# Value products of two head slots issued in turns, in both column halves of TensorE

**Profiler page.** The page is one execution under the profiler, slowest core; times in us unless marked ns, Lnnn a source line. Parts: engine busy times, 40 slices in busy tenths (PEclk is TensorE's granted clock), DMA queues, the critical chain, the costliest instruction groups (busy, mean ns, idle before and its releaser), DMA issues.

```text
span 1207.2 us, 12264 instructions
## 1 busy us (share of the span) xinstructions
PE 1102.5 (91%) x5040; PEld 510.7 (42%) x5040; DVE 291.7 (24%) x386; ACT 233.3 (19%) x291; POOL 30.8 (3%) x38
## 2 busy tenths in 40 slices
PE   5999999999999999898989999898999898989877
PEld 5987787733333333333332323232323232323235
DVE  4454575511121111111111111111112020202025
ACT  4554644221020110101010101010102010101033
POOL 2400000000000000000000000000000000000001
PEclk8999999999999999999999999999999999999999
DMA  9952247789999999999999999999999999999971
GB/s 298 313 219 97 104 148 262 291 359 427 428 428 427 430 428 426 431 428 427 430 428 427 431 428 427 431 428 427 431 428 427 431 428 427 431 427 427 429 327 53
DMA packets 37300, 449.46 MB, mean 372 GB/s; under 512 B 4191, under 2 KB 7931, under 8 KB 10556
## 3 DMA queue, kind: packets, MB, share of 16 engines
q1 hardware_dynamic: 35536, 444.10, 88.2%
q0 software_dynamic: 784, 2.65, 0.7%
q10 hardware_dynamic: 956, 2.36, 0.7%
HBM read 448.03 MB, written 1.07 MB: 372 GB/s over the span
## 4 chain that ended last, share of the span: by engine, by line
PE 54%; DMA 35%; DVE 8%; issue 2%; ACT 1%; DVEq 0%; SPq 0%; POOLq 0%; POOL 0%; ACTq 0%
DMA ring<-in_w_moe 34%; PE ps L1272 29%; PE ps L1000 6%; PE ps L1002 5%; PE ps L1001 5%; DVE work L943 2%; DVE work L939 2%; DVE work L938 1%; PE ps L1321 1%; PE ps L1244 1%; PE ps L1299 1%; DVE stage L947 1%; PE ps L1072 1%; PE ps L1095 1%; DMA ring<-in_w_in 1%
## 5 line engine op out<-in xcount | busy, mean ns | idle before, releaser
L1272 PE MATMUL ps<-ring,xt 128*64 128x512 f32 x2048 | 453.3, 595 | 47.8 <-DMA ring<-in_w_moe 47.7
L1272 PEld LDWEIGHTS ps<-ring,xt 128*64 128x64 f32 x2048 | 141.7, 137 | 352.2 <-issue 263.0
L1272 PE MATMUL ps<-ring,stage 128*64 128x512 f32 x1024 | 224.1, 595 | 0.0
L1272 PEld LDWEIGHTS ps<-ring,stage 128*64 128x64 f32 x1024 | 72.2, 137 | 145.0 <-issue 145.0
L938 DVE TENSOR_SCALAR work<-ps 128x512 f32<-128x512 f32 x32 | 22.0, 688 | 457.4 <-PE ps L1272 457.4
L622 ACT ACTIVATE work<-work 128x512 f32<-128x512 f32 x32 | 20.2, 630 | 579.0 <-DVE work L938 579.0
L952 DVE TENSOR_TENSOR h<-h,ps 128x1024 f32<-128x1024 f32 x32 | 39.1, 1221 | 326.2 <-PE ps L1321 326.2
L704 DVE TENSOR_TENSOR w_lo<-ring,w_hi 128x2048 fp32r<-128x2048 f32 x31 | 74.0, 2389 | 56.2 <-ACT w_hi L453 56.2
L1000 PE MATMUL ps<-w_hi,x_hi 128*128 128x512 f32 (+1 forms) x192 | 75.3, 392 | 3.7 <-ACT x_hi L568 3.2
L1321 PE MATMUL ps<-stage,late 128*128 128x512 f32 x128 | 58.7, 601 | 18.8 <-issue 17.6
L1001 PE MATMUL ps<-w_hi,x_lo 128*128 128x512 f32 (+1 forms) x192 | 73.9, 385 | 0.0
(11 more groups left out here) (176 smaller groups left out, 745.9 us busy)
## 6 DMA issues: line engine op xcount, KB each, us to landing
ring<-in_w_moe SPq DMA_DIRECT2D x192, 2048.0 KB, 31.5
ring<-in_w_in SPq DMA_DIRECT2D x10, 2048.0 KB, 8.1
ring<-in_w_out SPq DMA_DIRECT2D x2, 2048.0 KB, 7.8
ring<-in_w_ple_gate SPq DMA_DIRECT2D x2, 2048.0 KB, 35.4
ring<-in_w_in SPq DMA_DIRECT2D x3, 1024.0 KB, 9.4
ring<-in_w_gmlp_out SPq DMA_DIRECT2D x1, 2048.0 KB, 7.8
ring<-by_dist SPq DMA_DIRECT2D x1, 1536.0 KB, 12.8
h<-in_x SPq DMA_DIRECT2D x2, 512.0 KB, 4.8
```

Source lines behind the costliest of these rows:

```text
L1272: last = eng.matmul(o[r, :], x[:, r], w[:, e, cw, n0:n0 + BLKN], start=False, stop=stop, skip_group_check=True)
```

**Starting point.**

| what | before |
|---|---|
| median of the runs | 1209.1 us |
| profiled execution | 1209.05 us, span 1207.2 us |
| TensorE busy over the span | 1102.5 us (91%) |
| window 60 to 85 us: TensorE busy, DMA share | 25.00 of 25.00 us, 0.55 |
| window 85 to 150 us: TensorE busy, DMA share | 65.00 of 65.00 us, 0.30 |
| window 300 to 1150 us: TensorE busy, DMA share | 776.72 of 850.00 us, 1.01 |
| granted clock in 60 to 200 us | 1.00 |
| value products (L1095), 72 instructions | 9.6 us busy |
| logits (L1072), 48 instructions | 9.9 us busy (3.7 and 6.2) |
| transposes of the weights (L1084), 36 instructions | 5.6 us busy |

**Reference program.**

```python
logits = jnp.einsum('bnqrhe,bnkrhe->bnrhqk', qb, kk) * (E ** -0.5) + bias
w = jnp.exp(logits - m); den = jnp.sum(w, axis=-1)
num = jnp.einsum('bnrhqk,bnkrhe->bnqrhe', w, vv)
lse = m + jnp.log(den); out = num / den
alpha = jax.nn.softmax(jnp.stack(lses, axis=2), axis=2)   # over the 3 groups
att = jnp.sum(alpha[..., None] * outs, axis=2)
```

**Modification.** Units are counted so that two neighbours are an even and an odd slot of the same block: (slot 0, block 0), (1, 0), (0, 1), (1, 1), (2, 0), (3, 0), (2, 1), (3, 1). The value products of both are issued together after the second one's weights are copied, one product of the even slot and one of the odd slot in turns; `probT` has two buffers for that. The logits of a pair of block 0 are issued together and in turns as well, into banks 3 and 4; those of block 1 are issued unit by unit. The load of `pT`, which shares SBUF with the second buffer, waits for the last value products, and on that queue it now stands behind two square roots of the MLP's normalisation.

```diff
@@ -134,7 +134,7 @@
     qkT = scratch[:, 3072:6144].rearrange("p (c t) -> p c t", c=12)
     vsb = scratch[:, 6144:7680].rearrange("p (b n) -> p b n", b=TB)
     prob = stage[:, 0:1536].rearrange("p (b g s) -> p b g s", b=2, g=GROUPS)
-    probT = stage[:, 1536:2304]
+    probT = stage[:, 1536:3072].rearrange("p (q n) -> p q n", q=2)
     gain_moe = emb[:, 0, :]
     gain_final = work[:, 0:D]
     pT = stage[:, 2560:3072].rearrange("p (c t) -> p c t", c=2)
@@ -286,7 +286,13 @@
 
     def unit(u):
 
-        return u // TB, u % TB, u % TB + 1
+        return u // 4 * 2 + u % 2, u // 2 % TB, u // 2 % TB + 1
+
+    def scored(u):
+
+        if unit(u)[1]:
+            return bank(3, 2)[:, 0:3 * T].rearrange("p (g s) -> p g s", g=GROUPS)
+        return bank(3 + u % 2)[:, 0:3 * P].rearrange("p (g s) -> p g s", g=GROUPS)
 
     def group_piece(g):
 
@@ -404,10 +410,10 @@
         pool.wait_ge(small_in, 80)
         pool.tensor_tensor(wr[:, :, :], wr[:, :, :], cols[:, 2, :].unsqueeze(2).to_broadcast([P, KC, E]),
                            ALU.mult).then_inc(wr_ready, 1)
-        pool.wait_ge(skew_out, 16)
+        for b in range(TB):
+            root(ln_sq, b + 1, ln_var[:, b:b + 1], ln_ss[:, b:b + 1], ln_rstd[:, b:b + 1], 1.0 / GM, ln_root)
+        pool.wait_ge(pv_done, UNITS)
         pool.dma_start(pT, a["p"]).then_inc(pT_in, 16)
-        for b in range(TB):
-            root(ln_sq, b + 1, ln_var[:, b:b + 1], ln_ss[:, b:b + 1], ln_rstd[:, b:b + 1], 1.0 / GM, ln_root)
         for k in range(2, 4):
             rms_root(k)
         for k in range(4, 6):
@@ -502,11 +508,11 @@
 
             nk = unit(u)[2] * P
             eng.wait_ge(pT_done, u + 1)
-            if u:
-                eng.wait_ge(pv_done, u)
-            else:
+            if u >= 2:
+                eng.wait_ge(pv_done, u // 2 * 2)
+            elif u == 0:
                 eng.wait_ge(skew_out, 16)
-            eng.activation(probT[:, 0:3 * nk], bank(5, 2)[:, 0:3 * nk], ACT.Copy).then_inc(pT_ready, 1)
+            eng.activation(probT[:, u % 2, 0:3 * nk], bank(5, 2)[:, 0:3 * nk], ACT.Copy).then_inc(pT_ready, 1)
 
         high(W_V + 2)
         exponentials(0)
@@ -729,8 +735,7 @@
             eng.wait_ge(qk_done, u + 1)
             if u >= 2:
                 eng.wait_ge(pT_done, u - 1)
-            eng.scalar_tensor_tensor(out=w, in0=bank(3, 2)[:, 0:3 * T].rearrange("p (g s) -> p g s", g=GROUPS)[
-                :, :, 0:nk], scalar=HD ** -0.5, in1=btab[:, s::SLOTS_PER_GROUP, T - 1 - off::-1], op0=ALU.mult,
+            eng.scalar_tensor_tensor(out=w, in0=scored(u)[:, :, 0:nk], scalar=HD ** -0.5, in1=btab[:, s::SLOTS_PER_GROUP, T - 1 - off::-1], op0=ALU.mult,
                 op1=ALU.add).then_inc(qk_read, 1)
             eng.wait_ge(qk_read, u + 1)
             link(eng.tensor_reduce(row_max[:, u:u + 1], w, AX.XY, ALU.max))
@@ -1060,18 +1065,21 @@
                     last.then_inc(proj_done, 1)
             last.then_inc(piece_done, 1)
 
-        def unit_logits(u):
-            s, b, kb = unit(u)
+        def logits_of(units):
+
             eng.wait_ge(proj_free, G_V)
             eng.wait_ge(vals_ready, 1)
-            if u:
-                eng.wait_ge(qk_read, u)
+            if units[0]:
+                eng.wait_ge(qk_read, units[0])
             for g in range(GROUPS):
-                hd = g * SLOTS_PER_GROUP + s
-                r = slice(HD * (hd % 2), HD * (hd % 2 + 1))
-                last = eng.matmul(bank(3, 2)[:, g * T:g * T + kb * P], qkT[r, hd // 2, b * P:(b + 1) * P],
-                                  qkT[r, 6 + hd // 2, 0:kb * P], start=True, stop=True)
-            last.then_inc(qk_done, 1)
+                for u in units:
+                    s, b, kb = unit(u)
+                    hd = g * SLOTS_PER_GROUP + s
+                    r = slice(HD * (hd % 2), HD * (hd % 2 + 1))
+                    last = eng.matmul(scored(u)[:, g, 0:kb * P], qkT[r, hd // 2, b * P:(b + 1) * P],
+                                      qkT[r, 6 + hd // 2, 0:kb * P], start=True, stop=True)
+                    if g == GROUPS - 1:
+                        last.then_inc(qk_done, 1)
 
         def unit_transpose(u):
             s, b, kb = unit(u)
@@ -1084,17 +1092,21 @@
                     last = eng.transpose(bank(5, 2)[:, o:o + P], prob[:, u % 2, g, k * P:(k + 1) * P], ident)
             last.then_inc(pT_done, 1)
 
-        def unit_values(u):
-            s, b, kb = unit(u)
-            eng.wait_ge(pT_ready, u + 1)
+        def values_of_pair(u0):
+
+            eng.wait_ge(pT_ready, u0 + 2)
             eng.wait_ge(proj_free, G_UV)
-            o = bank(7)[HD * (s % 2):HD * (s % 2 + 1), s // 2 * T + b * P:s // 2 * T + (b + 1) * P]
+            _, b, kb = unit(u0)
             for g in range(GROUPS):
                 for k in range(kb):
-                    hd, t = g * SLOTS_PER_GROUP + s, (g * kb + k) * P
-                    last = eng.matmul(o, vsb[:, k, hd * HD:(hd + 1) * HD], probT[:, t:t + P],
-                                      start=g == 0 and k == 0, stop=g == GROUPS - 1 and k == kb - 1)
-            last.then_inc(pv_done, 1)
+                    for u in (u0, u0 + 1):
+                        s = unit(u)[0]
+                        o = bank(7)[HD * (s % 2):HD * (s % 2 + 1), s // 2 * T + b * P:s // 2 * T + (b + 1) * P]
+                        hd, t = g * SLOTS_PER_GROUP + s, (g * kb + k) * P
+                        last = eng.matmul(o, vsb[:, k, hd * HD:(hd + 1) * HD], probT[:, u % 2, t:t + P],
+                                          start=g == 0 and k == 0, stop=g == GROUPS - 1 and k == kb - 1,
+                                          skip_group_check=True)
+            last.then_inc(pv_done, 2)
 
 
         for p in range(W_V):
@@ -1102,17 +1114,21 @@
             if p == 0:
                 relative_bias()
         rows(W_V, G_V)
-        unit_logits(0)
+        logits_of((0, 1))
         rows(W_V + 1, G_V)
         rows(W_V + 2, G_V + 2, QKV - BLKN)
         unit_transpose(0)
         for u in range(1, UNITS):
-            unit_logits(u)
+            if unit(u)[1] == 0 and u % 2 == 0:
+                logits_of((u, u + 1))
+            elif unit(u)[1]:
+                logits_of((u,))
             rows(W_UV + u - 1, G_UV + (u - 1) // 2 * 2)
-            unit_values(u - 1)
+            if u % 2 == 0:
+                values_of_pair(u - 2)
             unit_transpose(u)
         rows(W_GA + 1, G_GA)
-        unit_values(UNITS - 1)
+        values_of_pair(UNITS - 2)
         rows(W_GA + 2, G_GA + 2)
         rows(W_GA + 3, G_GA + 2)
```

More of the change, by code:

```diff
@@ L406, in _ @@
                            ALU.mult).then_inc(wr_ready, 1)
-        pool.wait_ge(skew_out, 16)
-        pool.dma_start(pT, a["p"]).then_inc(pT_in, 16)
         for b in range(TB):
             root(ln_sq, b + 1, ln_var[:, b:b + 1], ln_ss[:, b:b + 1], ln_rstd[:, b:b + 1], 1.0 / GM, ln_root)
+        pool.wait_ge(pv_done, UNITS)
+        pool.dma_start(pT, a["p"]).then_inc(pT_in, 16)
         for k in range(2, 4):
```

**Forecast.** TensorE, never idle from about 64 to 144 us, was taken as the bound. Value products 3.9 us, logits 0.4 and fewer shape changes 0.3 were summed to about 4.5 us: 1204.8 us, between 1202.3 and 1208.6.

**Effect.** Change in run time: -0.45%.

The changed kernel took 1202.75 us (median of six, 1200.81 to 1203.51); the kernel before, run beside it, 1207.03 us. The ratio is 0.9955 with a 95% interval of 0.9940 to 0.9969, that is 5.4 us less, between 3.7 and 7.2. The profiled execution took 1201.51 us, its span is 1199.7 us.

A forecast was written before the change was run, and what follows sets the result against it.

The forecast's parts named there:

- TensorE bounds this part: From about 64 to 144 us: TensorE has no idle time, so time taken off it moves everything behind, ring's loads included.
- short products of 128 columns gain from turns: Value products, 122 ns each, should get shorter in turns; if they gain nothing and odd steps wait: 1213 us.
- The size of that term: Value products, 72 instructions: from 122 to 68 ns each, 3.9 us saved; load bound put at about 60 ns.
- the term of the logits: First block's logits, 0.93 us for six instructions, four times: full 128-column loads needed, so only 0.4 us counted.
- Fewer changes between shapes: TensorE's order of work: fewer changes between shapes give some 0.3 us more, an estimate.
- Waits for the softmax: Odd steps lose the value products ahead of their transposes: waits of at most 0.2 us in all.

**Why the prediction was right in its direction and short in its size.**

What the change did: before, the value products of a slot all went to one column half of the array, and the logits of a slot all came from one row half, so one half stood idle. From the first logits to the attention's output projection, the stretch in which all of this lies, TensorE took 91.15 us before and 83.90 us after, 7.25 us less. Experiments split this in steps, each measured over the same stretch. A visit is a run of value products, or of logits, issued together between other work; in turns means one product of one half, then one of the other.

| kernel | stretch, us | step | ratio to before |
|---|---|---|---|
| before | 91.15 | | 1 |
| value products of two units in one visit, both in the same half | 89.80 | -1.35 | 0.9983 (0.9967 to 0.9999) |
| an even and an odd slot in a visit, logits of block 0 in pairs, nothing in turns | 87.05 | -2.75 | 0.9966 (0.9953 to 0.9978) |
| the same with value products and logits in turns (the change) | 83.90 | -3.15 | 0.9955 (0.9940 to 0.9969) |

The main cause is that instructions of the two halves run side by side: about 5.3 of the 7.25 us, an estimate from the starts in the traces. 3.15 us of them need the turns. Another 2.2 come from mere neighbourhood: where six or more instructions for one half are followed by as many for the other, the second series starts while three of the first, issued earlier, still wait. By that the visits of the value products fell from 8.44 to 6.92 us in sum, and the two visits of twelve logits by some 0.34 us each. The remaining 1.9 us are fewer visits: 1.35 us in the second row of the table, where value products go in four visits in place of eight, and what is left of the 2.75 us, about 0.5, where the logits of block 0 go in two in place of four. With the value products alone taken out of turns the stretch was 86.40 us, with the logits alone 84.64 us; their losses, 2.50 and 0.74 us, add up to the 3.15 within 0.1.

Point by point:

- That TensorE bounds this part and that what it saves moves the rest: right. It was busy for 65.00 of the 65.00 us from 85 to 150 us before and after, and the first expert products began 7.4 us earlier in the profiled executions (245.13 against 252.55 us).
- That short products of 128 columns gain from turns: right. 24 instructions took 1.46 us, 61 ns each, and 12 took 0.81 us, where one had cost 122 ns and more; eighteen for one half in a row took 117 ns each. In these runs, then, an instruction in turns waits for its own half of the array and not for the other. The traces show this for two column halves, and for two row halves: twelve logits in turns took 0.87 us, six from one half 0.86. For the longer products of the experts, the kernel before shows 221 ns for an instruction of 512 columns in turns, and 439 ns for an fp32 one of 512 columns that fills the whole array (L1218, eight from 238.48 to 241.99 us), which agrees with two at a time there as well.
- The size of that term: 68 ns each and 3.9 us were assumed. No run shows 68 ns; the changed kernel shows 63 ns (4.54 us / 72), 61 in the visits of 24 and 67 in those of 12. Summed over the visits it went from 9.02 to 4.54 us, 4.5 us; 0.6 of it is the smaller number of visits. One half alone starts an instruction each 109 to 110 ns, and in turns both halves kept to that at once; only the first gap of a visit, 160 ns, is longer. So no cost of the weight loads shows beyond the pitch of one half.
- The step that failed is the term of the logits: "They need full 128-column loads, so I count 0.4 us for them". The bound in mind was that of products with only 32 columns to stream and loads of 128 partitions by 128 columns, 116 ns each. The logits' loads fill 64 partitions, one row half, and twelve of them in turns took 0.87 us, 72 ns each. Two visits after took 1.74 us for four before of 0.86 us, 1.7 us less and not 0.4; some 0.4 of the 1.7 are the two visits saved, the rest is overlap. A bound from an instruction that fills the whole array was carried over to one that fills half of it.
- Fewer changes between shapes, an estimate of 0.3 us: no run shows this term by itself; 1.0 us is what the stretch shows beside the two terms (7.25 less 4.5 and 1.7). By the spacing of starts half of it is in the transposes, 4.9 to 4.4 us in sum: six of them ahead of logits cost 0.75 us where they follow the projection and 0.81 us where they follow value products. The other half is in the projection's products between the visits. With fewer visits alone the stretch fell by 1.35 us, which includes the first gaps of four visits.
- Waits for the softmax, up to 0.2 us: right, with nothing in hand. In two steps the weights were ready only 0.07 us before their transposes began, and the second transpose came 148 and 155 ns after the first in place of 108, some 0.1 us in all if that is the wait.
- The prediction held the turns to be the whole mechanism. It had not asked what two slots of different halves do when they merely stand one after the other; that step is 2.75 us, 2.2 of them overlap.
- The sum was 4.5 us, the stretch gained 7.25. The whole time fell by 5.4 us (3.7 to 7.2), to 1202.75 us and so near the forecast of 1204.8, but partly by luck: the terms were too small by 2.8 us, and the timed runs show less than the stretch.

What stays in part open is why the whole time shows 1.8 us less than the stretch. A loss behind the attention is not seen: with the stretch taken off their spans, the profiled executions leave 1116.1 us before and 1116.4 us for the changed kernel, both at a mean granted clock of 0.991. Over all eight profiles the rest goes with that clock and not with the kernel: 1114.1 to 1115.8 us at 0.994 and 0.995, 1116.1 to 1116.9 at 0.989 to 0.992. In the second timing of the changed kernel, runs of equal mean clock lie about 7 us apart: medians of 1199.6 against 1206.7 us at 0.994, 1202.2 against 1209.2 at 0.991, 1205.1 against 1212.1 at 0.988. But only 2 of its 7 runs were at 0.994, and 12 of the 23 beside them of the kernel before. That would explain the smaller ratio by the mix of clocks. With so few runs it is not shown, and the one run at 0.994 in the first timing took 1201.5 us, only 5 us less. 7.25 us, a ratio of 0.9940, is at the edge of the interval of 0.9940 to 0.9969.

**What to carry to other kernels.**

Where products fill only half of the columns or half of the rows, put a neighbour of the other half next to them: two instructions of 128 columns took the time of one here (twelve value products 0.81 us where six took 0.80, twelve logits 0.87 where six took 0.86). Turns of one product gave the most; a plain seam gave three to four instructions' worth here (six for one half followed by six for the other took 1.08 us, where twelve for one half took 1.46). So if turns are awkward, short sequences of alternating halves keep most of it (24 instructions in turns of six: 1.73 us, against 1.46 in turns of two and 2.38 in a row). Take a bound for a load from an instruction with the same rows and columns, and read such a gain from the spacing of starts in the timeline, since the mean duration of one instruction stayed at 278 ns.

**What the hardware showed that was not expected.**

Between the halves of the array matmuls did not keep the order in which they were issued. No record names the half, but the pitch says it: one half alone never started value products less than 109 ns apart. With six instructions for one half followed by six for the other, all of the first starting before the second, the last start would come at least 1.14 us after the first; it came after 0.87 us. Starts at 89.13 and 89.29 us fall between those at 89.12, 89.23 and 89.34 of the other series. With eighteen instructions in a row for the same half nothing of the kind was seen: 2.11 us, one each 109 ns. If only the last instruction of one half overlapped the first of the other, a seam would save one step of a visit, and 24 instructions in turns of six would keep 21 steps of 109 ns, 2.3 us, an estimate from that pitch. In these runs the seam saved three to four steps (1.08 us in place of 1.46), and the 24 in turns of six took 1.73 us.

The first instruction of a visit of value products is followed by a gap of 160 ns and not 109, and the first projection product behind logits took 0.43 us in the chain of waits where its followers take 0.23:

```profile
63.80 0.87 PE ps L1079 x12
64.67 0.43 PE ps L1005
65.10 0.23 PE ps L1006
```

From the last logit's start to that of the second product behind it 0.54 us passed (64.40 to 64.94 us); from the last transpose's, which fills the whole array, only 0.34 (76.14 to 76.49). The extra 50 and 200 ns agree with a cost at each change between half and whole array, and the shorter step behind transposes too. This is the author's reading; no run here takes such a change away by itself.
